# Two-layer hybrid transformer with 64 routed experts: the shared expert's output products moved in between the first experts, and an expert's weight buffer refilled in two parts

### What does this kernel compute?

```python
D_MODEL, N_EXPERTS, TOP_K, EXPERT_FF, SHARED_FF = 1024, 64, 6, 256, 256

def moe_ffn(h, w_router, b_router, w1, w3, w2, ws1, ws3, ws2):
    scores = jax.nn.sigmoid((h @ w_router).astype(jnp.float32))
    _, idx = lax.top_k(scores + b_router.astype(jnp.float32), TOP_K)
    s_sel = jnp.take_along_axis(scores, idx, axis=-1)
    wts = s_sel / jnp.sum(s_sel, axis=-1, keepdims=True) * ROUTE_SCALE
    ...
    def step(acc, inp):
        toks, wr, e = inp
        xb = h_pad[toks]
        a = jax.nn.silu(xb @ w1[e]) * (xb @ w3[e])
        yb = (a @ w2[e]) * wr[:, None]
        return acc.at[toks].add(yb.astype(jnp.float32)), None
    ...
    shared = (jax.nn.silu(h @ ws1) * (h @ ws3)) @ ws2
    return (acc[:n_tok] + shared.astype(jnp.float32)).astype(h.dtype)
```

### Which lines change?

In layer 0 the order of the experts now begins with the four small ones that were left over at the end, and the rows of the small form are listed and gathered before the eight further rounds for the fuller experts. The shared expert's second pair of first products no longer waits for the first pair's gating (it has banks of its own), and its output products and their additions to the residual run two at a time after the turn of each of the first experts, in banks 6 and 7; its buffer counts as free that much later. When a buffer was last held by an expert, the loads of w1 and w3 into it wait only until that expert's products with w1 and w3 are done; the load of w2 waits, as before, for its last product.

```diff
+PER_EXPERT = 2
...
@@ -95,12 +95,12 @@
     big = BIGS[layer]
     if big in (0, NE):
         return tuple(range(NE))
-    first, small = list(range(EARLY, big)), list(range(big, NE))
-    after = list(range(EARLY))
-    for i, b in enumerate(first):
-        n = len(small) // len(first)
-        after += [b] + small[i * n:(i + 1) * n]
-    return tuple(after + small[len(first) * (len(small) // len(first)):])
+    n = (NE - big) // big
+    small = list(range(big, big + n * big))
+    taken = list(range(big + n * big, NE))
+    for i in range(big):
+        taken += [i] + small[i * n:(i + 1) * n]
+    return tuple(taken)
...
@@ -134,6 +134,7 @@
             given[held[LATENT]] = given[n - U_EXP + (U_OUT + 1 if EARLY_MERGE[n // UNITS] else U_GATE)]
             held[HIDDEN] = ("hidden", n // UNITS)
             given[held[HIDDEN]] = given[n - U_EXP + U_SHARED] - 0.5
+            given[n - U_EXP + U_SHARED] = given[n] + 2 * TOUT[n // UNITS] / PER_EXPERT - 0.5
...
-        a_sh = A[:, 0:1024].rearrange("p (j t) -> p j t", j=2)
+        a_sh = A[:, 4864:5888].rearrange("p (j t) -> p j t", j=2)
...
-            def expert_load(dst, w1, w3, w2, done):
+            def expert_load(dst, w1, w3, w2, done, w2_free=None):
                 for i, w in enumerate((w1, w3)):
                     sp.dma_start(dst[0][:, 2048 * i:2048 * i + 2048].rearrange("p (h n) -> p h n", h=2),
                                  w.rearrange("(h p c) f -> p h (c f)", h=2, p=P)).then_inc(done, 16)
+                if w2_free is not None:
+                    sp.wait_ge(*w2_free)
...
-                    slot_free(n)
+                    m, w2_free = PRIOR[n], None
+                    if isinstance(m, int) and m >= base + U_EXP:
+                        sp.wait_ge(*h_p.at(layer, m - base - U_EXP + 1))
+                        w2_free = unit_used(layer, m - base)
+                    else:
+                        slot_free(n)
                     e = i
-                    if ranked(layer) and i >= EARLY:
-                        if i == EARLY:
+                    if ranked(layer):
+                        if i == 0:
                             sp.wait_ge(*srt_ok.at(layer, 2))
                         at = COLUMN[layer][i]
                         e = sp.value_load(perm_i[0:1, at:at + 1], min_val=0, max_val=NE - 1)
                     expert_load(expert_slot(n), expert_of(moe_w1, layer, e), expert_of(moe_w3, layer, e),
-                                expert_of(moe_w2, layer, e), weights_in[PLACE[n]])
+                                expert_of(moe_w2, layer, e), weights_in[PLACE[n]], w2_free)
...
@@ -1043,9 +1051,9 @@
                 mm(bank[2][0:NE, 0:TOUT[layer] * P], place_of[0:NE, :], keys_t[:, 0:TOUT[layer] * P], start=True, stop=True
                    ).then_inc(srt_p.sem, 1)
 
-            def slot_table(layer):
-
-                pe.wait_ge(*idx_ok.at(layer, 1))
+            def slot_table(layer, n):
+
+                pe.wait_ge(*idx_ok.at(layer, 3 * n + 1))
                 nc.tensor.transpose(bank[7][:, 0:NE], top, ident[0:NE, 0:NE]).then_inc(rank_p.sem, 1)
 
             def router(layer):
@@ -1077,33 +1085,30 @@
                 w1 = w_slot(n)[:, 0:2048].rearrange("p (k c) -> p k c", k=KD)
                 w3 = w_slot(n)[:, 2048:4096].rearrange("p (k c) -> p k c", k=KD)
                 w2 = w_slot(n)[:, 4096:6144].rearrange("p (j d) -> p j d", j=2)
-                pe.wait_ge(*rb_ok.at(layer, TOUT[layer] - 1))
+                pe.wait_ge(*rb_ok.at(layer, TOUT[layer]))
                 for j in range(2):
-                    if j == 1:
-                        pe.wait_ge(*sh_a.at(layer, 1))
                     for i, w in enumerate((w1, w3)):
                         for k in range(KD):
-                            last = mm(bank[i][:, 0:size], w[:, k, j * P:(j + 1) * P], hT[:, k, 0:size],
+                            last = mm(bank[4 * j + i][:, 0:size], w[:, k, j * P:(j + 1) * P], hT[:, k, 0:size],
                                       start=(k == 0), stop=(k == KD - 1))
                             if ranked(layer) and (j, i, k) == (0, 0, 2):
                                 ranked_keys(layer)
+                            if (j, i, k) == ((1, 0, 3) if ranked(layer) else (1, 1, 0)):
+                                slot_table(layer, 0)
                     last.then_inc(sh_p.sem, 1)
-                    if j == (1 if ranked(layer) else 0):
-                        slot_table(layer)
-                pe.wait_ge(*sh_a.at(layer, 2))
-                pe.wait_ge(*rb_ok.at(layer, TOUT[layer]))
-                e = 0
-                for t in range(TOUT[layer]):
-                    for half in range(2):
-                        e += 1
-                        if e >= 3:
-                            pe.wait_ge(*sh_ok.at(layer, e - 2))
-                        for j in range(2):
-                            last = mm(bank[4 + e % 2][:, :], a_sh[:, j, t * P:(t + 1) * P],
-                                      w2[:, j, half * 512:(half + 1) * 512], start=(j == 0), stop=(j == 1))
-                        last.then_inc(sh_y.sem, 1)
-                pe.wait_ge(*sh_ok.at(layer, e))
-                pe.wait_ge(*rank_ok.at(layer, 1))
+
+            def shared_out(layer, u):
+                w2 = w_slot(layer * UNITS + U_SHARED)[:, 4096:6144].rearrange("p (j d) -> p j d", j=2)
+                t, half = u // 2, u % 2
+                if u == 0:
+                    pe.wait_ge(*sh_a.at(layer, 2))
+                    pe.wait_ge(*idx_ok.at(layer, 6 if ranked(layer) else 3))
+                if u >= 2:
+                    pe.wait_ge(*sh_ok.at(layer, u - 1))
+                for j in range(2):
+                    last = mm(bank[6 + u % 2][:, :], a_sh[:, j, t * P:(t + 1) * P], w2[:, j, half * 512:(half + 1) * 512],
+                              start=(j == 0), stop=(j == 1))
+                last.then_inc(sh_y.sem, 1)
...
@@ -1185,15 +1190,24 @@
                         pe.wait_ge(*y_a_ok.at(layer, e))
                     expert_out(form_of(layer, e), expert_slot(base + e)[1]).then_inc(y_p.sem, 1)
 
+                pe.wait_ge(*sh_a.at(layer, 1))
                 input_of(0)
+                if ranked(layer):
+                    slot_table(layer, 1)
                 for e in range(NE):
                     hidden_of(e)
                     if e + 1 < NE:
                         input_of(e + 1)
                     if e >= 1:
                         out_of(e - 1)
+                    if e == 0:
+                        pe.wait_ge(*sh_a.at(layer, 2))
                     turn_of(e)
+                    for u in range(PER_EXPERT * e, min(PER_EXPERT * e + PER_EXPERT, 2 * TOUT[layer])):
+                        shared_out(layer, u)
                 out_of(NE - 1)
+                pe.wait_ge(*sh_ok.at(layer, 2 * TOUT[layer]))
+                pe.wait_ge(*rank_ok.at(layer, 1))
...
-                if ranked(layer):
-                    then(v.tensor_copy(top[:, CAPS[1]:2 * CAPS[1]], top[:, 0:CAPS[1]]))
-                    shared_hidden(layer, 0)
-                    for r in range(ROUNDS, 2 * ROUNDS):
-                        take_out(rest, BIGS[layer], r)
-                    v.memset(tmp1, 0.0).then_inc(idx_ok.sem, 1)
-                else:
-                    v.tensor_copy(top[:, CAPS[1]:2 * CAPS[1]], top[:, 0:CAPS[1]]).then_inc(idx_ok.sem, 1)
-
-            def token_numbers(source):
-
-                yield v.tensor_scalar(key, source, 0.5, BIG, ALU.is_lt, ALU.mult)
-                yield v.scalar_tensor_tensor(out=key_m, in0=key, scalar=float(NT * P), in1=source, op0=ALU.add, op1=ALU.subtract)
-
-            def row_numbers(big):
-
-                if big:
-                    last = v.tensor_copy(row_of[:, 0:big], key_m[:, 0:big])
-                if big < NE:
-                    last = v.tensor_scalar(row_of[:, big:NE], key_m[:, big:NE], 2.0, cst[:, K_HALF:K_HALF + 1], ALU.mult, ALU.add)
-                return last
-
-            def weight_numbers(layer):
+                then(v.tensor_copy(top[:, CAPS[1]:2 * CAPS[1]], top[:, 0:CAPS[1]]))
+                v.memset(tmp1, 0.0).then_inc(idx_ok.sem, 1)
...
+            def fuller_slots(layer):
+
+                for r in range(ROUNDS, 2 * ROUNDS):
+                    take_out(left[:, 0:TOUT[layer] * P], BIGS[layer], r)
+                v.memset(tmp1, 0.0).then_inc(idx_ok.sem, 1)
...
+            def rows_of_form(layer, form):
+
+                n = 3 if ranked(layer) and form == 0 else 0
+                cols = (0, BIGS[layer]) if form == 0 else (BIGS[layer], NE)
+                dve.wait_ge(*rank_p.at(layer, 4 if n else 3))
+                for ins in token_numbers(bank[7], *cols):
                     then(ins)
-                told(row_numbers(BIGS[layer]), idx_ok, layer, 2)
-                told(weight_numbers(layer), idx_ok, layer, 3)
+                told(row_numbers(form, *cols), idx_ok, layer, n + 2)
+                told(weight_numbers(layer, *cols), idx_ok, layer, n + 3)
...
```

(68 more changed lines are left out.)

### What does the profiler show before the change?

How to read it: one execution, slowest core, us unless ns; L and a number is a source line. 1 busy time by engine, 2 the same in 40 slices (tenths; PEclk the granted TensorE clock), 3 DMA queues, 4 the chain that set the end, 5 groups by cost and what they waited for, 6 DMA issues and landing times.

```text
span 2419.5 us, 27983 instructions
## 1 busy us (share of the span) xinstructions
PE 2057.8 (85%) x10763; PEld 1170.7 (48%) x10763; DVE 639.3 (26%) x1551; ACT 359.0 (15%) x882; POOL 482.1 (20%) x414
## 2 busy tenths in 40 slices
PE   4998889999988988887889859888988988888875
PEld 1444444444444544444445427477855544444443
DVE  2165441111137311111111134533233111111111
ACT  1111221000101111111111122112111111111111
POOL 0000000000001343333333310000002444444442
PEclk8999899999999999899999979988999999999998
DMA  9112873222116799999999952212348999999995
GB/s 328 61 62 96 314 255 116 73 87 78 62 47 267 278 381 373 364 365 349 353 357 373 357 180 96 87 44 87 131 152 312 396 395 383 383 383 378 381 387 167
DMA packets 201264, 589.07 MB, mean 243 GB/s; under 512 B 31640, under 2 KB 38590, under 8 KB 200492
## 3 DMA queue, kind: packets, MB, share of 16 engines
q1 hardware_dynamic: 162720, 531.92, 57.8%
q0 software_dynamic: 35728, 45.26, 7.8%
q10 hardware_dynamic: 2684, 10.10, 1.1%
HBM read 579.29 MB, written 45.05 MB: 258 GB/s over the span
## 4 chain that ended last, share of the span: by engine, by line
PE 50%; DMA 28%; SPq 11%; DVE 7%; issue 3%; ACT 1%; POOLq 0%; DVEq 0%; POOL 0%
DMA ring<-in_moe_w 12%; DMA f_rows<-A 12%; PE bank L992 12%; PE bank L719 8%; SPq L536 7%; PE bank L1124 3%; PE bank L1023 3%; PE bank L1129 3%; PE bank L996 3%; SPq L538 3%; PE bank L649 3%; PE bank L1152 2%; DMA Y<-in_moe_w 2%; DMA ring<-in_w_mod 2%; PE bank L968 1%
## 5 line engine op out<-in xcount | busy, mean ns | idle before, releaser
L1129 PE MATMUL bank<-ring,B 128*64 128x256 f32 x2880 | 380.3, 424 | 133.1 <-DMA ring<-in_moe_w 132.3
L1129 PEld LDWEIGHTS bank<-ring,B 128*64 128x64 f32 x2880 | 222.5, 153 | 270.8 <-DMA ring<-in_moe_w 149.6
L2333 POOL DMA_INDIRECT f_rows<-A x128 | 204.4, 1597 | 635.5 <-DMA f_rows<-A 387.4
L992 PE MATMUL bank<-hT,ring 128*128 128x512 f32 (+1 forms) x768 | 285.9, 526 | 1.1 <-ACT Y L2173 1.1
L1866 DVE TENSOR_TENSOR B<-bank,B 128x128 f32<-128x128 f32 (+1 forms) x128 | 39.4, 308 | 776.9 <-ACT B L2231 776.9
L719 PE MATMUL bank<-hT,ring 128*128 128x512 f32 (+1 forms) x608 | 223.1, 521 | 2.3 <-DVE hT L1313 1.2
L992 PEld LDWEIGHTS bank<-hT,ring 128*128 128x128 f32 x768 | 146.9, 192 | 131.3 <-issue 123.1
L1152 PE MATMUL bank<-ring,B 128*64 128x256 f32 x1440 | 175.2, 385 | 0.0
L719 PEld LDWEIGHTS bank<-hT,ring 128*128 128x128 f32 x608 | 115.9, 192 | 104.4 <-issue 96.4
L2327 POOL DMA_INDIRECT B<-h_rows,A x128 | 134.1, 1048 | 103.0 <-issue 79.6
L2231 ACT ACTIVATE B<-bank 128x128 f32<-128x128 f32 (+1 forms) x128 | 37.1, 290 | 714.9 <-PE bank L1129 593.3
(11 more groups left out here) (334 smaller groups left out, 2047.1 us busy)
## 6 DMA issues: line engine op xcount, KB each, us to landing
ring<-in_moe_w SPq DMA_DIRECT2D x306, 1024.0 KB
hT<-in_moe_w SPq DMA_DIRECT2D x52, 1024.0 KB
ring<-in_w_mod SPq DMA_DIRECT2D x16, 3072.0 KB
ring<-in_w_gate SPq DMA_DIRECT2D x16, 2048.0 KB
Y<-in_moe_w SPq DMA_DIRECT2D x26, 1024.0 KB
ring<-in_w_in SPq DMA_DIRECT2D x4, 3072.0 KB
ring<-in_w_branch SPq DMA_DIRECT2D x16, 512.0 KB
ring<-in_w_out SPq DMA_DIRECT2D x4, 2048.0 KB
```

Of the source, the lines that this page charges most:

```text
L992: last = mm(bank[c % 2][:, 0:size], wg[:, k, c * P:(c + 1) * P], hT[:, k, 0:size], start=(k == 0), stop=(k == KD - 1))
L1129: last = mm(bank[2][64 * j:64 * j + 64, 0:256].rearrange("p (i f) -> p i f", i=2), xT[:, at:at + 64], w13[:, :, k, j * P:(j + 1) * P], sta ...
L2333: pool.indirect_dma_start(out=rows_of(f_rows[acc], layer, form), out_offset=bass.IndirectOffsetOnAxis(ap=rows, axis=0), in_=ysb[:, slot, 0 ...
```

### What were the times without the change?

| | before |
|---|---|
| time, median of three runs | 2416.12 us (2415.71 to 2417.3) |
| the profiled execution: its own time | 2421.31 us |
| its span in the profile | 2419.5 us, granted TensorE clock 0.933 |
| TensorE matmul busy | 2057.8 us (85%) |
| VectorE / ScalarE / GpSimd busy | 639.3 / 359.0 / 482.1 us |
| DMA | 589.07 MB, mean 243 GB/s |
| chain that ended last, by engine | PE 50%, DMA 28%, SPq 11%, DVE 7% |
| its costliest DMA pieces | ring<-in_moe_w 12%, f_rows<-A 12% |
| small form, TensorE at w1 and w3 (L1129 on ring) | 380.3 us busy, idle before it 133.1 us, nearly all for ring<-in_moe_w |

### What happened to the run time?

Change in run time: -0.41%.

| | before | after |
|---|---|---|
| time, median (runs) | 2416.39 us (8) | 2406.95 us (8), 2403.28 to 2411.42 |
| ratio | | 0.9959, 95% interval 0.9945 to 0.9972 |
| span of the profiled execution | 2419.5 us | 2402.5 us |
| DMA moved | 589.07 MB | 589.07 MB |
| granted TensorE clock, mean | 0.933 | 0.937 |

The change makes the kernel faster by 0.41%, about 10 us. The two profiled spans differ by 17.0 us, more than the medians, so I cut them into stages. The layer 0 stage is counted from its first expert weight load to the read of the summed rows, the layer 1 stage from its first expert weight load to the write of the output.

The account below looks back on a forecast made before the run. DMA engines were taken to bind the experts' steady stretch, so only unused DMA time at each stage's start counted: 2416 - 14 (layer 0) - 5 (layer 1) = 2397 us, range 2383 to 2409 us.

Parts of the forecast that it names:

- the step that only the start counts: Expert stages: a cheaper step inside the steady stretch is worth nothing; what counts is unused DMA time before it.
- The timing of the first replacement: Layer 0's expert start: first replacement of w1 and w3 expected near 783 us, more than 30 us earlier.
- three quarters of the unused time won: Start of each expert stage: of 19.2 us and 7 us unused DMA time, 14 us and 5 us won.
- the shared output products among the first experts: First experts: spread shared products make each take TensorE longer and w2 still waits; three quarters of unused time counted.
- the 5 us forecast for layer 1: Layer 1's expert start: three quarters of the 7 us of unused DMA time counted as won.
- The rival: Weights queued further ahead delay the serial additions (290 us) by a tenth: 29 us lost, 2426 us; chance of slower 0.06.

### Why was the prediction right on the direction and too high on the gain?

The forecast was 2397 us, 19 us below before, from 14 us in layer 0 and 5 us in layer 1, with a range from 2383 to 2409 us. The kernel took 2406.95 us: faster, and inside the range by 2 us, but with half of the forecast gain (ratio 0.9959, interval 0.9945 to 0.9972).

**Main cause of the measured gain.** The 64 experts' weights pass through five buffers, and once they are refilled in turn the DMA engines are always busy (share 1.01 over 460 us of layer 0, before and after). The gain comes from the start of each layer's experts: the first few replacements of w1 and w3 (the first loads into a buffer that an expert has held) go on the queue earlier. This part alone, put on the kernel before, gave 0.9967 (0.9955 to 0.998). The whole change with the early release kept only for the loads of the first nine experts gave 0.9963, the same as the whole change; with the early release undone 0.9988 was left. The parts do not add up: in layer 0 the early release alone won 6.4 us, the rest of the change without it 4.6 us, both together 7.0 us. The steady rate in layer 0 stood at 363 GB/s before and after and between 362 and 365 GB/s in every run, so the step that only the start counts was right for layer 0. The Trainium skill has a related rule for transfers (Perfetto Trace Analysis, DMA Optimizations): "If DMA engines are generally idle, splitting DMAs into smaller sections may allow the overall task to complete sooner." Here no transfer became smaller; what was split is the wait of an expert's three loads. The traces agree with the rule's condition: the split won time at the start, where the DMA share was 0.52 in a window before, and nothing more where it was at 1.0.

**The timing of the first replacement came out, and said less than it seemed to.** It was expected near 783 us and came at 784.12 us, instead of 815.43 us. The prediction shows no working for it. And the kernel before had sent a fifth set of weights at 795.80 us, into the shared expert's buffer, so set for set the queue was ahead by 11.7 us for w1 and w3 and by 2.3 us for w2, not by 31 us.

**The step that failed is the term "three quarters of the unused time won".** The prediction counted the time in which the DMA engines had nothing to move, 19.2 us in layer 0 and 7 us in layer 1, and took three quarters as won. Of the 19.2 us the stage won 7.0 (36%), and in layer 1 it won 1.0, which is not clear of the spread. The count itself was good: with the shared expert's output products moved eight experts later, the stages were 19.4 and 6.7 us shorter than before. The prediction had named what would be in the way, the shared output products among the first experts, and then priced it far too low. What it missed is that at the start TensorE is the engine that frees buffers: it was busy 20.00 of 20 us in both windows from 800 to 840 us. A first expert has 6.4 us of TensorE work of its own, and its two shared products add 3.6 us, so buffers came free about every 9.9 us, while 3.15 MB of weights take 8.2 to 8.7 us at the 363 to 386 GB/s that the full queues showed; DMA must then wait in each round. In all it is 14.4 us of such work in layer 0 (four experts) and 7.2 us in layer 1 (two). Moving the same products eight experts later, where the DMA share stayed at 1.04 and 1.03 while they ran, gave 0.9893 (2387.96 us): 12.4 us less in the layer 0 stage and 5.7 us less in layer 1 than the kernel after. Cut to 64 columns where they stand, they gave back 9.9 us in layer 0 and 3.0 us in layer 1. So spreading the products over the first experts cost more than the 10 us by which the forecast missed. Holding the shared expert's buffer longer was the rival reason for the shortfall, and it falls: the later placement holds it longer still, and is faster. That placement also changes which buffer is refilled when; the narrowed products change no order and already bring 9.9 of the 12.4 us; for the remaining 2.5 us the two are not told apart.

**What the parts are worth in layer 0.** The forecast gave the early release, the earlier gather and the moved output one sum. Taken apart: the early release alone gives 6.4 us. With the output products spread as well, but a big expert in the lead whose gather waits for all sixteen rounds, the stage is 664.8 us, 7.5 us longer than with the early release alone and no shorter than before. Four small experts in the lead, with their earlier gather, take 8.1 us off again. In layer 1, which has no ranking and so no small lead, the rest of the change without the early release costs 2.9 us (629.0 against 626.1, at the edge of the spread), and the early release only makes that good.

**Layer 1 has a second limit.** The early release alone put the last weight load of layer 1 on the queue 6.8 us earlier and won only 1.5 us in the stage. The first addition of an expert's rows was not earlier (78.2 us after the stage's start in both), and the additions, each waiting for the last, follow one another every 8.7 us on the mean. In the trace of that kernel the chain of waits runs over 63 of the 64 additions, before over 32, after the change over 21. With the products eight experts later it runs over one alone, the last, and over weight loads ahead of it. In the two kernels whose first addition came 7 us earlier than before, the one with the products eight experts later and the one with them narrowed, the stage was 6.7 and 3.9 us shorter; with the early release undone the first was 4.5 us earlier, but the weights came late and the stage was longer. So it seems to take both. That the additions bind there fits all this, but no run took them away, so it stays argued, and with it that weights alone would not have brought the 5 us forecast for layer 1.

**The rival did not show.** More weights queued were to delay the serial additions by a tenth and bring 2426 us. The spacing of the additions in layer 1 is the same before and after (the 8th to the 56th took 416 and 418 us), as the steady rate is.

**What the profile could not show by one pair.** The profiled spans differ by 17.0 us and the medians by 9.4 us; 6.9 us of the spans' difference lie between the two expert stages, a part that took 367.0 to 377.1 us in eight traces whatever was changed. Cut to its stages the pair gives 8.0 us.

### What carries over to other kernels?

Where a stage is bound by transfers into a ring of buffers, look at what frees the first buffers: until the transfers keep themselves busy, other work on that engine delays a refill, and in the steady stretch the same work cost no time that the stage shows. So put side work (here the shared expert's output) behind the start, where the transfers stay full while it runs, not among the first items, and lead with items that release their buffer soonest. The Trainium skill advises to interleave regimes in which different engines are the most contended (Perfetto Trace Analysis, Optimization Strategy). The runs here agree only with the place right: two products per expert from the first expert gave a ratio of 0.9959, no better than the 0.9967 of the early release without any such spreading, and from the ninth expert 0.9893.

### What did the runs show of the hardware?

In layer 1 an addition of 64 rows (256 KB) into HBM by indirect DMA took 6.9 to 8.7 us while weights moved (the first 59 of the 63 in the chain of waits of the kernel with the early release alone, where the last four, behind the weights, took 3.6 to 4.7 us). The chain of waits at the end of layer 1 after the change shows the same step (start, us, what); there the rate of all DMA fell from 321 GB/s in 2355 to 2360 us to 109 GB/s in the next 5 us:

```profile
2355.41 8.87 DMA f_rows<-A
2365.24 6.55 DMA f_rows<-A
2372.71 3.68 DMA f_rows<-A
2377.32 4.44 DMA f_rows<-A
2382.68 4.13 DMA f_rows<-A
```

I had not expected that one serial transfer of 256 KB would take about twice as long beside full queues, which puts the additions (8.7 us apart) nearly in step with the 3 MB of weights per expert (8.8 us apart).
